# A two-layer expert trunk: the next group's routing cut into steps between dot products, and the gate exponentials moved ahead of ScalarE's share of the mixer

**Profile.** How to read it: one execution, slowest core, us unless ns; L and a number is a source line. 1 busy time by engine, 2 the same in 40 slices (tenths; PEclk the granted TensorE clock), 3 DMA queues, 4 the chain that set the end, 5 groups by cost and what they waited for, 6 DMA issues and landing times.

```text
span 1592.9 us, 19996 instructions
## 1 busy us (share of the span) xinstructions
PE 1031.7 (65%) x6910; PEld 696.3 (44%) x6910; DVE 1118.6 (70%) x3143; ACT 467.7 (29%) x966; POOL 502.6 (32%) x541
## 2 busy tenths in 40 slices
PE   8998876748634477877574467777576444444444
PEld 8996643525401265656362156655364111111111
DVE  2546778776557776987755767997865777777765
ACT  4111463111101344743111334753222111111112
POOL 0013333333223332332422333332332333333330
PEclk9999877858955699988797689887889666665556
DMA  9999899999999999999999999999999999999996
GB/s 368 409 351 400 366 404 418 418 421 418 417 418 421 421 396 411 411 419 385 421 417 418 422 419 412 399 395 391 411 419 414 422 422 421 421 422 422 422 422 246
DMA packets 105109, 646.25 MB, mean 406 GB/s; under 512 B 11648, under 2 KB 15616, under 8 KB 37424
## 3 DMA queue, kind: packets, MB, share of 16 engines
q0 software_dynamic: 76032, 553.68, 84.2%
q1 hardware_dynamic: 25600, 89.30, 14.1%
q10 hardware_dynamic: 3376, 1.98, 0.4%
HBM read 643.87 MB, written 1.05 MB: 405 GB/s over the span
## 4 chain that ended last, share of the span: by engine, by line
DMA 38%; PE 30%; DVE 18%; issue 4%; ACT 3%; POOL 3%; DVEq 2%; another core or an unknown queue 0%; ACTq 0%; POOLq 0%
DMA ring<-in_uv_dram,expert 32%; PE ps L770 15%; DVE ring L1389 8%; PE ps L946 8%; DMA wring<-in_wall_dram 7%; POOL ring L453 3%; DVE side L1445 2%; PE ps L959 2%; PE ps L777 1%; PE ps L996 1%; PE ps L934 1%; DVE posf L1214 1%; DVE mix L1406 1%; ACT osb L710 1%; ACT L522 0%
## 5 line engine op out<-in xcount | busy, mean ns | idle before, releaser
L1389 DVE CUSTOM_DVE_ANT_0 ring<-ring,ps 128x1024 f32<-128x1024 f32 x528 | 634.7, 1219 | 298.3 <-DMA ring<-in_uv_dram,expert 217.8
L453 POOL DMA_INDIRECT ring<-in_uv_dram,expert x528 | 500.5, 948 | 1058.7 <-PE ps L946 731.6
L946 PE MATMUL ps<-ring,mix 128*32 128x512 f32 x2096 | 362.7, 827 | 314.3 <-DVE mix L1406 309.4
L946 PEld LDWEIGHTS ps<-ring,mix 128*32 128x32 f32 x2096 | 67.4, 136 | 515.8 <-DVE mix L1406 373.1
L608 ACT ACTIVATE gel<-dots 128x4 f32<-128x4 f32 x131 | 26.9, 205 | 702.0 <-DVE dots L1389 663.7
L770 PE MATMUL ps<-yT,wring 128*128 128x128 f32 (+1 forms) x1120 | 148.4, 291 | 54.3 <-DMA wring<-in_wall_dram 35.3
L770 PEld LDWEIGHTS ps<-yT,wring 128*128 128x128 f32 x1120 | 139.5, 199 | 69.2 <-DMA wring<-in_wall_dram 36.1
L959 PE MATMUL ps<-sel,osb 128*128 128x16 f32 x512 | 82.3, 305 | 73.4 <-ACT osb L710 70.3
L959 PEld LDWEIGHTS ps<-sel,osb 128*128 128x128 f32 x512 | 78.9, 243 | 109.8 <-ACT osb L710 105.8
L649 ACT ACTIVATE side<-ident,params 128x128 f32<-128x128 f32 x310 | 97.7, 389 | 25.7 <-PE ps L996 24.8
L934 PE MATMUL ps<-ident,yg 128*128 128x128 f32 x264 | 49.9, 352 | 63.4 <-DVE dots L1389 63.4
(11 more groups left out here) (267 smaller groups left out, 1145.5 us busy)
## 6 DMA issues: line engine op xcount, KB each, us to landing
wring<-in_wall_dram SPq DMA_DIRECT2D x98, 512.0 KB
ring<-in_wall_dram SPq DMA_DIRECT2D x40, 512.0 KB, 15.2
kept<-in_wall_dram SPq DMA_DIRECT2D x28, 512.0 KB, 15.8
ring<-in_uv_dram,expert POOLq DMA_INDIRECT x528
osb<-in_wall_dram SPq DMA_DIRECT2D x3, 512.0 KB, 12.8
out_dram<-fo ACTq DMA_DIRECT2D x14, 64.0 KB
hT<-in_xT_dram ACTq DMA_DIRECT2D x1, 576.0 KB, 16.5
hT<-in_xT_dram SPq DMA_DIRECT2D x2, 256.0 KB, 3.4
```

Source lines behind the costliest of these rows:

```text
L453: pool.indirect_dma_start(out=ring[:, SLOTS[i], :], out_offset=None, in_=uv, in_offset=bass.IndirectOffsetOnAxis(ap=expert[:, n % 2, k:k + ...
L946: mm = pe.matmul(po[32 * j:32 * j + 32, half, :], mix[:, k, :], ring[:, slot, D + 512 * half:D + 512 * (half + 1)], start=(q == 0), stop=( ...
L1389: nc.vector.tensor_tensor_reduce(out=row, in0=row, in1=yrep, scale=1.0, scalar=0.0, op0=ALU.mult, op1=ALU.add, accum_out=dots[:, k:k + 1]) ...
```

**Old kernel.**

| what | value |
| --- | --- |
| time, median of 3 | 1594.12 us (1591.94 to 1594.59) |
| profiled execution | 1594.65 us, span 1592.9 us |
| DMA moved | 646.25 MB, mean 406 GB/s |
| VectorE busy | 1118.6 us (70%) |
| TensorE busy | 1031.7 us (65%) |
| ScalarE busy | 467.7 us (29%) |
| chain that ended last | DMA 38%, PE 30%, DVE 18%, issue 4%, ACT 3%, POOL 3% |
| GB/s in most 20 us stretches of gathers | 417 to 423 |
| 20 us stretches between 160 and 1560 us under 400 GB/s (start: GB/s) | 180: 309; 220: 383; 580: 356; 720: 364; 1000: 376; 1040: 374; 1080: 389; 1100: 374 |
| VectorE's wait for gathers, 150 to 1560 us | 208.6 us in 149 waits |

**Computes.**

```python
q = (yt @ w_q).reshape(T, 8, 2, 128)                    # 8 heads, 2 halves
s = einsum('thpc,pnc->thpn', q, sub_keys)               # 128 scores in each half
val, idx = top_k(s, 16)
cand = val[:, :, 0, :, None] + val[:, :, 1, None, :]    # 16 x 16 sums
top_val, top_pos = top_k(cand.reshape(T, 8, 256), 16)
expert = take_along_axis(idx0 * 128 + idx1, top_pos)    # 16 of 16384 experts
gate = softmax(top_val)
act = gate * gelu(einsum('thkd,td->thk', u[expert], y)) # dot products with u rows
out = einsum('thk,thkd->td', act, v[expert])            # weighted sum of v rows
```

**Modification.** VectorE's routing of the next group ran in two blocks: one behind the fourth dot of quarter 0 and one behind the fourth dot of quarter 1, each ahead of that quarter's `weights`. After the change it runs in eight steps, one behind each of these eight dots (the best eight of the remainder moves from quarter 3 to the first step). On ScalarE the final root (of layer 1) and the gate exponentials go from the end of the group to the fourth quarter, behind its gelu and ahead of `front` and `side`.

```diff
 # ScalarE
                     if n or q:
                         gelu(n, q)
+                    if q == 3:
+                        if n > G0:
+                            final_root(n - 1)
+                        gates(n + 1)
                     front(4 * n + q)
                     side(n, q)
...
-                if n > G0:
+                if n == N - 1:
                     final_root(n - 1)
                 if n > G0 + 1:
                     put(n - 2)
-                if n + 1 < N:
-                    gates(n + 1)
...
 # VectorE
+            def route(n, q, i):
+                if q == 0 and n + 1 < N:
+                    if i == 0:
+                        route_rest()
+                    if i == 1:
+                        route_pairs(n + 1)
+                    if i == 2:
+                        route_taken()
+                    if i == 3:
+                        route_last()
+                if q == 1 and n + 1 < N:
+                    if i == 0:
+                        route_parts()
+                    if i == 1:
+                        keys_of(slice(0, TOPK), hot)
+                    if i == 2:
+                        halves_of(hot)
+                    if i == 3:
+                        sums_of(n + 1, slice(0, TOPK), hot).then_inc(s_idx, 1)
+                if q == 2 and i == 3 and n > G0 + 1:
+                    finish(n - 2)
+                if q == 3 and i == 3 and n + 2 < N:
+                    route_best(n + 2)
...
                         elif n:
                             side(n - 1, 3, i)
-                    if q == 0 and n + 1 < N:
-                        route_pairs(n + 1)
-                    if q == 1 and n + 1 < N:
-                        route_experts(n + 1)
-                    if q == 2 and n > G0 + 1:
-                        finish(n - 2)
-                    if q == 3 and n + 2 < N:
-                        route_best(n + 2)
+                        route(n, q, i)
                     weights(n, q)
```

More of the change, by code:

```diff
@@ L1143, in route_first @@
             def route_first():
+                dve.drain()
+                for s in range(2):
+                    nc.vector.max_index(idx[:, s, 8:16], val[:, s, 8:16], rest[:, s, :])
                 best_pairs(0)
@@ L1164, in route_best, with route_rest @@
                 last.then_inc(s_psc, 1)
+            def route_rest():
                 dve.drain()
@@ L1167, in route_best @@
                     nc.vector.max(val[:, s, 8:16], rest[:, s, :])
-            def best_pairs(n):
                 dve.drain()
@@ L1173, in best_pairs @@
                     nc.vector.max_index(idx[:, s, 8:16], val[:, s, 8:16], rest[:, s, :])
+            def best_pairs(n):
+                dve.drain()
                 nc.vector.tensor_tensor(cand, val[:, 0, :].unsqueeze(2).to_broadcast([P, TOPK, TOPK]),
@@ L1184, in route_pairs, with route_taken @@
                 best_pairs(n)
+            def route_taken():
                 dve.drain()
@@ L1188, in route_pairs, with route_parts, parts_of @@
                 nc.vector.tensor_scalar(negm[:, :], topv[:, 0:1], -1.0, None, ALU.mult)
+            def route_last():
                 dve.drain()
                 nc.vector.max(topv[:, 8:16], c2).then_inc(s_top, 1)
-            def route_experts(n):
+            def route_parts():
                 dve.drain()
                 nc.vector.max_index(topp[:, 8:16], topv[:, 8:16], c2)
-                rows_of(n, slice(0, TOPK), hot).then_inc(s_idx, 1)
-            def rows_of(n, ks, hot, keys=TOPK):
-                count = ks.stop - ks.start
+                parts_of(slice(0, TOPK))
+            def route(n, q, i):
[21 more added lines that the diff above has]
+                    route_best(n + 2)
+            def rows_of(n, ks, hot, keys=TOPK):
+                parts_of(ks, keys)
+                keys_of(ks, hot, keys)
+                halves_of(hot, keys)
+                return sums_of(n, ks, hot)
+            def parts_of(ks, keys=TOPK):
                 dve.drain()
@@ L1202, in rows_of, with keys_of @@
                 nc.vector.tensor_scalar(posu[:, 1, ks], topp[:, ks], keys - 1, None, ALU.bitwise_and)
+            def keys_of(ks, hot, keys=TOPK):
+                count = ks.stop - ks.start
                 dve.drain()
@@ L1208, in rows_of, with halves_of @@
                                             iota16[:, 0:keys].unsqueeze(1).to_broadcast([P, count, keys]), ALU.is_equal)
+            def halves_of(hot, keys=TOPK):
                 dve.drain()
@@ L1211, in rows_of, with sums_of @@
                     nc.vector.tensor_tensor(hot[:, s, :, :], hot[:, s, :, :],
-                                            idxf[:, s, 0:keys].unsqueeze(1).to_broadcast([P, count, keys]), ALU.mult)
+                                            idxf[:, s, 0:keys].unsqueeze(1).to_broadcast([P, hot.shape[2], keys]), ALU.mult)
+            def sums_of(n, ks, hot):
                 dve.drain()
```

**Estimate beforehand.** Transfers bound the kernel, and only low stretches can give time back: three of eight at about 1.2 us, 3.6 us in all. 1594.1 - 3.6 = 1590.5 us, range 1584 to 1596.

**Effect.** New time over old: 1.0035, so close to no change.

The changed kernel takes 1601.09 us (median of 8, 1595.53 to 1603.07) against 1594.36 us for the kernel before on the same chip (median of 8, 1591.94 to 1596.16): a ratio of 1.0035 with a 95% interval from 1.0024 to 1.0046 (the medians alone give 1.0042), so slower by about a third of a percent. Single executions scatter: three of the eight took 1595.5 to 1597.5 us, the other five 1601.0 to 1603.1. The profiled execution is one of the longer ones: 1602.63 us, with a span of 1600.9 us. It moves the same 646.25 MB.

A forecast was written before the change was run, and what follows sets the result against it.

The forecast's parts named there:

- earlier releases are worth nothing where the DMA engines are full: Undisturbed groups, 422 GB/s: slots freed earlier only lengthen a queue never empty; weights some 2 to 3 us earlier gain nothing.
- The step that failed: In the low stretches, VectorE has the same instructions ahead of the same weights, so quarter 1 ends unchanged: no gain.
- the low stretches: Eight stretches under 400 GB/s between 160 and 1560 us, about 21 us lost together against 422; only these can give time back.
- Nothing changes in the first 160 us: Start of the kernel: no change counted there, nor behind the last gather.
- The gain of 3.6 us from the moved gates: ScalarE, three of eight low stretches: sum and next release up to 1.4 us earlier, counted at about 1.2 us each.
- The slow case that was named: Fourth quarter: ScalarE's exponential, root and table loads, some 3 us, delay diagonals; two such quarters give 1600 us; slower 0.14.

**Why the prediction was wrong.**

The forecast was 1590.5 us and faster; measured were 1601.09 us and slower (1594.36 us before). The main cause: in groups 1 to 4, where most of the attention of layer 0 runs, the steps put the routing ahead of the fourth dot of quarters 0 and 1. ScalarE's gelu waits for that dot, ScalarE's copies out of PSUM stand behind the gelu, TensorE's attention matmuls wait for the copies, and the weighted sum that frees ring slots stands behind those matmuls. With the two blocks put back in these four groups alone the kernel took 1592.42 us instead of 1601.09. With all steps kept, and only ScalarE's copies put ahead of its gelu in two quarters, it took 1594.06 us. With nothing cut up, but the blocks moved one dot ahead in the same groups, it took 1602.34 us. The kernel before, timed beside these, took 1593.5 us. In the second quarter of group 2, where most of the delay arose, two weighted sums stood 14.8 to 16.5 us apart in the three kernels with a late fourth dot and the copies behind the gelu, and 10.3 to 11.6 us in the other five, by one profiled execution of each.

Point by point:

- That transfers bound the kernel, and that earlier releases are worth nothing where the DMA engines are full, held: both kernels move 422 GB/s in the undisturbed stretch from 1300 us. There, as forecast, the weights of quarter 0 come sooner behind their fourth dot: 3.7 us in the kernel before, 1.0 us in the changed one, in group 27.
- The step that failed said of the low stretches, in which VectorE and TensorE are nearly solid: "the same instructions stand ahead of the same weights, so quarter 1 ends when it did". For VectorE this is true to 0.1 us (9.1 against 9.2 us from weights to weights in group 2). But a quarter ends on TensorE, with the weighted sum, and there the distance from one sum to the next grew from 10.6 to 16.0 us. The prediction took the block as time that VectorE spends ahead of the weights. It did not ask what ScalarE and TensorE did meanwhile: the block of 3.8 us was the cover under which they did the attention pieces that stand ahead of the weighted sum.
- "Nothing changes in the first 160 us" failed too, the other way. There the changed kernel moved 390 GB/s against 382, 3.0 us of transfers. The other four kernels with steps in group 0 moved 384 to 391 there, the two others without them 381 and 383. In the first quarter of group 0 VectorE of the kernel before waited 1.4 us for gathers; with the steps in these waits it did not wait, and from the first gather to the first one on a freed slot it was 21.4 us instead of 22.8. Where the rest of the 3.0 us came from is open. These transfers hid a part of the loss.
- The gain of 3.6 us from the moved gates (the table load and the exponential taken out of the way of a copy that TensorE's sum waits for, in three low stretches) did not come. With the gates moved alone the kernel took 1595.07 us, a ratio of 1.0005 with an interval from 0.9996 to 1.0015 (the kernel before beside it: 1593.56 us). TensorE's wait for the copy, counted at up to 1.4 us, only shrank from 1.37 to 1.21 us around 587 us: the copy was now held by the weighted sum ahead of it.
- The slow case that was named put 1600 us on ScalarE's exponentials, which would delay the convolution's diagonals that TensorE takes in the fourth quarter. The time came out near that by luck, in another way: the gates alone cost nothing, and the loss stood in the attention groups, not where the diagonals are made.

The clock made it larger. Behind the 1.90 us in which TensorE waited for the copy in the second quarter of group 2, the attention matmuls of that quarter (27 records) ran at a granted clock of 0.50 and took 6.59 us, against 3.85 us at 1.00 before. The Trainium skill, "TensorE: Matmul & The Clock Gate", in "What's actually happening", describes a clock that is halved by default and set free by activity, with 1.2 and 2.4 GHz as its only two levels; the trace agrees, with 0.50 and 1.00 in these two windows.

That ScalarE could not make the copy first, although the matmuls whose result it takes had run at 232 us, is seen in the changed kernel's rows of that quarter: gelu at 234.52, copy at 234.63 us. The Trainium skill, "PSUM — Partial Sum Buffer", in "Engine vs sequencer instructions", calls the queues of ScalarE, VectorE and GpSimd strict FIFO; the trace agrees, and the kernel in which the copy stands ahead has it at 231.79 us, before a gelu at 235.30.

What stays open is what the mixer stretches of layer 1 took. The kernel with the steps and without the moved gates moved 401 GB/s from 940 to 1220 us, against 406 before and 411 in the changed kernel, so a part of that kernel's loss (1601.28 us) stood there in its profile. Over all eight kernels the five with the moved gates moved 407 to 411 GB/s in this stretch and the three without 401 to 406. That hints at a gain from the gates, but each kernel was profiled once, and with the gates moved alone the time did not fall, so it is not shown. The two kernels that kept the steps there and lost nothing (1592.42 and 1594.06 us) show that these stretches are not the main cause.

**What to carry to other kernels.**

A block of work behind the last producer of a stage may be the cover for what other engines do with that stage's result: before cutting it up and moving it ahead of the producer, look at what waits for that producer on every engine, and what stands behind the waiting instruction in its queue. Here the steps between the dots cost nothing on balance in the 28 groups outside the attention stretch (1592.42 us with the blocks put back in the other four), and in the first group, where the dots waited for data, the transfers ran ahead. They cost time in the attention groups, where TensorE hung on the last dot through ScalarE. On an engine that works for two chains, an instruction that frees another engine's buffer should not stand behind a wait for the slower chain, nor the other way round: the same edit won 7.0 us (1601.09 to 1594.06) in two quarters, and with a third quarter only 1.5 us (1599.61), as there the copies held up the gelu, and VectorE waited 7.13 us for it.

**What the runs showed of the hardware that had not been expected.**

A wait of 1.90 us on TensorE, after a stretch in which it had also waited 5.94 us for weights, was followed by a granted clock of 0.50 through 6.6 us of matmuls without a gap, and through the weighted sum behind them (3.64 us against 1.92 us before). The attention matmuls took 2.7 us longer than before and the sum 1.7 us, together more than the wait itself. The kernel before had also waited 5.71 us for the same weights, and its attention matmuls ran at 1.00. Over all eight kernels, by one profiled execution of each, the three in which TensorE waited for this copy (1.90, 2.28 and 3.22 us) ran these matmuls at 0.50 to 0.56, and the five in which it did not wait ran them at 1.00. The sum is not tied to that wait alone: with the copies ahead in three quarters it took 3.60 us without it.
